# Order of value products in prompt attention, and selected plus sliding attention of the sample group in one stage

### What does this kernel compute?

```python
def _fox_attend(q, q_pos, cq, k, v, ck):
    s = jnp.einsum('bqhd,bshd->bhqs', q, k).astype(F32) * (HEAD_DIM ** -0.5)
    s = s + jnp.transpose(cq, (0, 2, 1))[..., None] - jnp.transpose(ck, (0, 2, 1))[:, :, None, :]
    mask = jnp.arange(k.shape[1])[None, :] <= q_pos[:, None]
    p = _masked_softmax(s, mask)
    return jnp.einsum('bhqs,bshd->bqhd', p.astype(v.dtype), v)

def _nsa_compress(kc, vc, w_cmp):
    B, L, D = kc.shape
    N = L // NSA_CMP_BLOCK
    blocks = lambda a: a[:, :N * NSA_CMP_BLOCK].reshape(B, N, NSA_CMP_BLOCK, D)
    kcmp = jnp.einsum('bnjd,jd->bnd', blocks(kc), w_cmp[0])
    vcmp = jnp.einsum('bnjd,jd->bnd', blocks(vc), w_cmp[1])
    cmp_end = (jnp.arange(N) + 1) * NSA_CMP_BLOCK - 1
    return kcmp, vcmp, cmp_end

def _nsa_core(q, pos, gates, kcmp, vcmp, cmp_end, ks_blk, vs_blk, kw, vw, kw_pos):
    B, Q, H, D = q.shape
    N, NS = kcmp.shape[1], ks_blk.shape[1]
    scale = D ** -0.5
    s_c = jnp.einsum('bqhd,bnd->bhqn', q, kcmp) * scale
    p_c = _masked_softmax(s_c, cmp_end[None, :] <= pos[:, None])
    o_c = jnp.einsum('bhqn,bnd->bqhd', p_c.astype(q.dtype), vcmp)
    ratio = NSA_SEL_BLOCK // NSA_CMP_BLOCK
    imp = jnp.sum(p_c, axis=1)
    imp = jnp.pad(imp, ((0, 0), (0, 0), (0, NS * ratio - N))).reshape(B, Q, NS, ratio).sum(-1)
    blk = jnp.arange(NS)
    forced = (blk[None, :] == pos[:, None] // NSA_SEL_BLOCK) | (blk[None, :] == 0)
    causal = blk[None, :] * NSA_SEL_BLOCK <= pos[:, None]
    imp = jnp.where(forced, SEL_FORCED, jnp.where(causal, imp, SEL_INVALID))
    n_top = min(NSA_TOPK, NS)
    top_val, top_idx = lax.top_k(imp, n_top)
    ks_g = jax.vmap(lambda kb, ix: kb[ix])(ks_blk, top_idx)
    vs_g = jax.vmap(lambda vb, ix: vb[ix])(vs_blk, top_idx)
    tok = top_idx[..., None] * NSA_SEL_BLOCK + jnp.arange(NSA_SEL_BLOCK)
    m_s = (top_val[..., None] >= 0.0) & (tok <= pos[None, :, None, None])
    s_s = jnp.einsum('bqhd,bqkjd->bhqkj', q, ks_g) * scale
    p_s = _masked_softmax(s_s.reshape(B, H, Q, -1), m_s.reshape(B, 1, Q, -1))
    o_s = jnp.einsum('bhqm,bqmd->bqhd', p_s.astype(q.dtype), vs_g.reshape(B, Q, -1, D))
    s_w = jnp.einsum('bqhd,bkd->bhqk', q, kw) * scale
    dist = pos[:, None] - kw_pos[None, :]
    p_w = _masked_softmax(s_w, (dist >= 0) & (dist < NSA_WINDOW) & (kw_pos[None, :] >= 0))
    o_w = jnp.einsum('bhqk,bkd->bqhd', p_w.astype(q.dtype), vw)
    return gates[..., 0:1] * o_c + gates[..., 1:2] * o_s + gates[..., 2:3] * o_w

def _nsa_sample(q, kv6, gates, w_cmp, past_kv4, win_buf):
    P, T, WB = past_kv4.shape[1], q.shape[1], win_buf.shape[1]
    full = jnp.concatenate([past_kv4.astype(kv6.dtype), kv6[:, :, :4]], axis=1)
    kcmp, vcmp, cmp_end = _nsa_compress(full[:, :, 0], full[:, :, 1], w_cmp)
    ks_blk, vs_blk = _sel_blocks(full[:, :, 2]), _sel_blocks(full[:, :, 3])
    win = jnp.concatenate([win_buf.astype(kv6.dtype), kv6[:, :, 4:]], axis=1)
    kw_pos = P - WB + jnp.arange(WB + T)
    pos = P + jnp.arange(T)
    o = _nsa_core(q, pos, gates, kcmp, vcmp, cmp_end, ks_blk, vs_blk, win[:, :, 0], win[:, :, 1], kw_pos)
    return o, win[:, -WB:]
```

### Which lines change?

```diff
--- before.py
+++ after.py
@@ -1451,9 +1451,10 @@
                             maximum(a + 1, n)
                         if s == 1 and (a, gr) in plan.turn_at:
                             turn(plan.turn_at[a, gr])
-                        back = before(a, gr, 1)
-                        if back and s % 2:
-                            weigh(back[0], 2 * back[1] + s // 2)
+                    back = before(a, gr, 1)
+                    if back:
+                        for n in range(2):
+                            weigh(back[0], 2 * back[1] + n)
             for n in range(2):
                 weigh(NJ - 1, 2 * plan.groups[-1] - 2 + n)
 
 
 
-def stage_sample_sel(nc, I, O, S, K):
-    stage_sample(nc, I, O, S, K, "sel")
-
-
-def stage_sample_win(nc, I, O, S, K):
-    stage_sample(nc, I, O, S, K, "win")
+def stage_sample_nsa(nc, I, O, S, K):
+
+    with Room(nc, "smp_nsa") as r:
+        kv, kw = r.sb("kv", [P, NB, NPAGE, 4 * HD]), r.sb("kw", [P, NB, WT, 2 * HD])
...
+        def load_pages(eng, b, half):
+            for p in range(half * HALF_, (half + 1) * HALF_):
+                page = eng.value_load(pt[0:1, b * NPAGE + p:b * NPAGE + p + 1], min_val=0, max_val=159)
+                eng.dma_start(kv[:, b, p, :], I["cache_nsa_kv"][bass.ds(page, 1), :, :].rearrange("o p n -> (o p) n")
+                              ).then_inc(loaded[half][b], 16)
...
+        @block.sync
+        def _(sp):
+            sp.dma_start(pt[:], I["page_table"]).then_inc(pt_loaded, 16)
+            sp.wait_ge(pt_loaded, 16)
+            for b in range(NB):
+                load_pages(sp, b, 0)
+            n = 0
+            for b in range(NB):
+                sp.dma_start(O["nsa_win_s"][b, 0:WIN - NT, :], I["state_nsa_win"][b, NT:WIN, :]).then_inc(stored, 16)
+                sp.dma_start(O["nsa_win_s"][b, WIN - NT:WIN, :], S["win_kv"][L + NT * b:L + NT * (b + 1), :]).then_inc(stored, 16)
+                n += 2
+            for done, src, g in ((o_cmp, ocT, G_CMP), (o_win, woT, G_WIN), (o_sel, oT, G_SEL)):
+                sp.wait_ge(done, 1)
+                sp.dma_start(group(g), src[:]).then_inc(stored, 16)
+                n += 1
+            sp.wait_ge(stored, 16 * n)
+
...
+            pool.wait_ge(pt_loaded, 16)
+            for b in range(NB):
+                load_pages(pool, b, 1)
...
+            def quarter(b):
+                return slice(TS * (b // 2), TS * (b // 2 + 1))
+
+            for b in range(NB):
+                pe.wait_ge(w_loaded[b], 16)
+                if b:
+                    pe.wait_ge(w_keys, b)
+                for t in range(WT):
+                    last = turn_(p_t[0:HD, t * P:(t + 1) * P], kw[:, b, t, 0:HD], ident[:])
+                last.then_inc(w_turned, 1)
+                pe.wait_ge(w_keys, b + 1)
+                mm(p_c[quarter(b), :], qz[0:HD, b, :, :].rearrange("d u r -> d (u r)"), kT[0:HD, 0, :],
+                   start=b % 2 == 0, stop=b % 2 == 1).then_inc(w_scored, 1)
+
+            def turn(b, g):
+                n = 2 * b + g
+                pe.wait_ge(loaded[g][b], 16 * HALF_)
+                if n >= 2:
+                    pe.wait_ge(k_done, n - 1)
+                else:
+                    pe.wait_ge(setup_out, 1)
+                for q in range(4):
+                    p = g * HALF_ + 2 * q
+                    turn_(p_x[g][0:HD, q * P:(q + 1) * P], kv[:, b, p, 2 * HD:3 * HD], ident[:])
+                    last = mm(p_x[g][HD:P, q * P:(q + 1) * P], kv[:, b, p + 1, 2 * HD:3 * HD], ident[:], start=True, stop=True)
+                last.then_inc(turned, 1)
+
+            def score(b, g):
+                pe.wait_ge(k_done, 2 * b + g + 1)
+                for half in range(2):
+                    rows = slice(half * HD, (half + 1) * HD)
+                    last = mm(p_s[quarter(b), 2 * g + half, :], qz[rows, b, :, :].rearrange("d u r -> d (u r)"), kT[rows, g, :],
...
+            def compress(b):
...
+                for g in range(4):
+                    last = mm(p_c[TS * g:TS * (g + 1), :], ind[:], prod[:, g, :, :].rearrange("p n d -> p (n d)"),
+                              start=True, stop=True)
...
+            for b in range(NB):
+                turn(b, 0)
+                turn(b, 1)
+                if b:
+                    turn_compressed(b - 1)
+                score(b, 0)
+                score(b, 1)
+                compress(b)
...
+            def weigh(out, tiles, probs, values, new):
+                for b in range(NB):
+                    at = slice(b * HD, (b + 1) * HD)
+                    for n in range(len(tiles)):
+                        q = n % 4
+                        last = mm(out[TS * q:TS * (q + 1), at], probs[:, n, quarter(b)], values(b, tiles[n]), start=n < 4,
...
+            def sum_quarters(out, src):
+                for b in range(NB):
+                    last = mm(out[0:HD, b * TS:(b + 1) * TS], src[:, b * HD:(b + 1) * HD], fold[:], start=True, stop=True)
...
+            q_src = S["feat"][R_NQ:R_NQ + GW, L:T].rearrange("(h d) t -> d h t", h=NH)
+            for half in range(2):
+                act.dma_start(qT[half * HD:(half + 1) * HD, :, :], q_src).then_inc(consts, 16)
+            for n, row in enumerate((R_KS, R_KW)):
+                act.dma_start(knT[:, n, :], S["feat"][row:row + HD, L:T]).then_inc(consts, 16)
+            for b in range(NB):
+                act.dma_start(kw[:, b, :, :], I["state_nsa_win"][b].rearrange("(t p) n -> p t n", p=P)).then_inc(w_loaded[b], 16)
+            act.dma_start(vn[:, 0, :], O["nsa_kv_s"][:, 3 * HD:4 * HD]).then_inc(consts, 16)
+            act.dma_start(vn[:, 1, :], S["win_kv"][L:T, HD:2 * HD]).then_inc(consts, 16)
+            for n in range(4):
+                for k in range(2):
+                    act.dma_start(wrep[32 * n:32 * n + 32, k * HD:(k + 1) * HD], I["nsa_cmp_w"][k]).then_inc(consts, 16)
+            for b in range(NB):
+                act.wait_ge(w_turned, b + 1)
+                if b:
+                    act.wait_ge(w_scored, b)
+                a.activation(kT[0:HD, 0, :], p_t[0:HD, :], ACT.Copy).then_inc(w_keys, 1)
...
+            for b in range(NB):
+                for g in range(2):
+                    n = 2 * b + g
+                    act.wait_ge(turned, n + 1)
+                    if n >= 2:
+                        act.wait_ge(scored, n - 1)
+                    elif n == 0:
+                        act.wait_ge(w_scored, NB)
+                    a.activation(kT[:, g, :], p_x[g][:], ACT.Copy).then_inc(k_done, 1)
+                act.wait_ge(comp_mm, b + 1)
+                if b:
+                    act.wait_ge(c_turned, b)
+                a.activation(cs[:], p_c[:], ACT.Copy).then_inc(cs_done, 1)
...
@@ -4320,7 +4699,7 @@
     "lf_rows": (NB, NPAGE * PAGE * NH), "lf_sums": (NB, NH, PAST),
 }
 STAGES = [stage_project, stage_select, stage_attend, stage_hgrn, stage_lru,
-          stage_sample_fox, stage_sample_sel, stage_sample_win, stage_sample_hgrn, stage_memory, stage_mix,
+          stage_sample_fox, stage_sample_nsa, stage_sample_hgrn, stage_memory, stage_mix,
           stage_cross, stage_sample_xa, stage_cross_out, stage_ff]
```

245 lines of the change are left out of this document (added).

### What does the profiler show before the change?

How to read it: one execution, slowest core, us unless ns; L and a number is a source line. 1 busy time by engine, 2 the same in 40 slices (tenths; PEclk the granted TensorE clock), 3 DMA queues, 4 the chain that set the end, 5 groups by cost and what they waited for, 6 DMA issues and landing times. The chain is left out here.

```text
span 4826.2 us, 52517 instructions
## 1 busy us (share of the span) xinstructions
PE 3945.5 (82%) x18602; PEld 2804.6 (58%) x18602; DVE 1974.0 (41%) x3085; ACT 1477.7 (31%) x2405; POOL 600.2 (12%) x934
## 2 busy tenths in 40 slices
PE   8999955999983653887449985567999999999997
PEld 6778833555553542555224433335888888888876
DVE  3031046666555774322212323253344344343333
ACT  3131132444444543200002213142343343343232
POOL 2010002444561001111001000010000000000000
PEclk9999957999996676755559997588999999999999
DMA  4233223110101014432244311254233333333222
GB/s 148 77 116 102 70 46 78 38 38 25 45 25 53 27 52 162 150 109 59 49 142 126 100 35 36 72 191 134 94 120 118 100 122 118 102 116 101 79 79 72
DMA packets 282379, 425.56 MB, mean 88 GB/s; under 512 B 74997, under 2 KB 172645, under 8 KB 280693
## 3 DMA queue, kind: packets, MB, share of 16 engines
q1 hardware_dynamic: 224696, 291.36, 18.8%
q0 software_dynamic: 36624, 124.08, 8.0%
q10 hardware_dynamic: 20832, 7.13, 0.6%
HBM read 340.09 MB, written 84.50 MB: 88 GB/s over the span
## 5 line engine op out<-in xcount | busy, mean ns | idle before, releaser
L2960 PE MATMUL ff_p<-ff_h,ff_wl 128*128 128x512 f32 x1024 | 403.0, 394 | 24.2 <-DVE ff_wl L3168 17.1
L3168 DVE TENSOR_TENSOR ff_wl<-ff_w_raw,ff_w 128x2048 fp32r<-128x2048 f32 x128 | 293.4, 2292 | 309.5 <-ACT ff_w L3056 308.7
L3021 PE MATMUL ff_p<-ff_w,ff_yl 128*128 128x512 f32 x1024 | 404.6, 395 | 12.4 <-DVE ff_yl L3178 9.6
L3021 PE MATMUL ff_p<-ff_wl,ff_yh 128*128 128x512 f32 x1024 | 401.6, 392 | 0.0
L3021 PE MATMUL ff_p<-ff_w,ff_yh 128*128 128x512 f32 x1024 | 401.2, 392 | 0.0
L2960 PE MATMUL ff_p<-ff_hl,ff_w 128*128 128x512 f32 x1024 | 400.8, 391 | 0.0
L2960 PE MATMUL ff_p<-ff_h,ff_w 128*128 128x512 f32 x1024 | 400.6, 391 | 0.0
L1489 ACT ACTIVATE att_e<-att_p 128x512 f32<-128x512 f32 (+3 forms) x432 | 209.8, 506 | 373.2 <-PE att_p L1378 370.4
L3056 ACT ACTIVATE ff_w<-ff_w_raw 128x2048 fp32r<-128x2048 f32 x128 | 244.6, 1911 | 150.2 <-PE ff_p L3021 113.0
L1541 DVE TENSOR_REDUCE att_mx<-att_p 128x1 f32<-128x512 f32 (+3 forms) x432 | 234.8, 574 | 130.2 <-PE att_p L1409 89.7
L3178 DVE TENSOR_TENSOR ff_yl<-ff_y,ff_yh 128x512 fp32r<-128x512 f32 x256 | 171.5, 689 | 202.2 <-ACT ff_yh L3070 202.2
(11 more groups left out here) (729 smaller groups left out, 7353.8 us busy)
## 6 DMA issues: line engine op xcount, KB each, us to landing
ff_w_raw<-in_w_ff SPq DMA_DIRECT2D x128, 1024.0 KB, 5.2
att_raw<-scratch_feat SPq DMA_DIRECT2D x72, 256.0 KB, 4.1
scratch_feat<-proj_f SPq DMA_DIRECT2D x68, 256.0 KB, 2.0
smp_fox_kv<-in_cache_fox_kv SPq DMA_DIRECT2D x64, 256.0 KB, 5.4
smp_fox_kv<-in_cache_fox_kv POOLq DMA_DIRECT2D x64, 256.0 KB, 5.8
proj_w_raw<-in_w_in POOLq DMA_DIRECT2D x24, 512.0 KB, 4.1
proj_w_raw<-in_w_in POOLq DMA_DIRECT2D x40, 256.0 KB, 4.0
proj_x<-in_x_prompt POOLq DMA_DIRECT2D x16, 512.0 KB, 4.3
```

What stands on the lines that cost most here:

```text
L2960: last = mm(p[:, bank, :], lhs(a, c), b[:, c, :], start=(c == 0 and a is wl), stop=(c == KC - 1 and a is w and b is h))
L3021: last = mm(bank, a[:, v % NY, cols], b[:, U % 2, o:o + 512], start=(q == 0 and s == 0 and a is yl), stop=(q == UB - 1 and s == 3 and a is ...
L3168: v_.tensor_tensor(wl[:, U % 2, :], w_raw[:, U % 2, :], w[:, U % 2, :].bitcast(F32), ALU.subtract).then_inc(w_lo, 1)
```

### What were the times without the change?

| | before |
|---|---|
| median of 3 | 4831.94 us |
| profiled execution | 4827.88 us |
| its span | 4826.2 us |
| mean granted clock of TensorE | 0.864 |
| TensorE busy | 3945.5 us (82%) |
| VectorE busy | 1974.0 us (41%) |
| ScalarE busy | 1477.7 us (31%) |
| GpSimd busy | 600.2 us (12%) |

### Did it help?

New time over old: 0.9578, so faster.

The changed kernel took 4624.65 us in the median of 4 runs (4619.41 to 4638.16), the kernel before 4831.42 beside it: a ratio of 0.9578, interval 0.9556 to 0.9600. The forecast was 4628. The profiled execution has a span of 4625.0 us against 4826.2, 201.2 less.

| stretch | before | after | difference |
|---|---|---|---|
| up to the attention's first load | 743.5 | 745.0 | +1.5 |
| attention | 725.9 | 676.0 | -49.9 |
| prompt HGRN and RG-LRU (unchanged) | 387.8 | 393.0 | +5.2 |
| sample FoX (unchanged) | 215.8 | 215.2 | -0.6 |
| sample selected and window | 318.3 | 158.7 | -159.6 |

The account below looks back on a forecast made before the run. TensorE was taken to bound the attention and, at half clock, the old page loop. From 4827.9 us, 44 for the attention and 159.6 for the merged stage left 4624.3; plus 4.1 for the median, 4628. Own range 4600 to 4655.

Parts of the forecast that it names:

- page loop: New sample stage, eight requests of 16 pages: first at half clock, seven at full clock, 61 us.
- behind the loop: New sample stage after the page loop: selection, weighing at 16.6 us, copies, store and end, 47.5 us together.
- Value steps together, 32 us: Attention: two value steps side by side save form changes, about 0.30 us for each of 107 pairs, 32 us.
- Shorter output wait, 16 us: Attention: the moved step waits less for VectorE to write the previous block's output, 16 us off 25.5.
- 4 us for VectorE's bursts: Attention: four scores and up to four maxima in a row make VectorE free banks late, 4 us lost.
- Rival B: Attention: the value-step change brings nothing because VectorE's bursts between scores become the wait; 4672 us, chance 9%.
- To the first matmul: New stage's start: 12.8 us of DMA issues, 5 for landing, then setup products and VectorE's work; 19.5 us.
- rival A: Page loop: the clock stays at half throughout, loop 104 us, stage 201.7; 4671 us, chance 27%.
- Pairs: Page loop: eight alternating transposes and products a request take 1.7 to 4.7 us at full clock, middle 3.2.
- Scores and compressions: Page loop at full clock, per request: scores on row halves 1.9 us, compressions on column quarters 0.85 us.
- rival C: New stage: parts of the array don't overlap and the clock stays low, stage 302 us; 4771 us, chance 6%.
- Rival D: New stage: each form change holds back the next weight load; at 1.7 us extra each, 4859 us, chance 3%.

Follow-up runs that it names:

- experiment 3: Changed kernel with the attention's two late value steps apart, one behind the third score and one behind the fourth: 4660.5 us, attention 709.8 us.
- experiment 4: Changed kernel with both value steps of the attention together, but already behind the second score: 4717.6 us, attention 775.8 us.
- Experiments 7 and 8: Changed kernel, first with ten small constant loads ahead of the window loads, 4610.9 us; then instead with page issues held until all constants landed, 4613.8 us.
- experiments 5 and 6: Changed kernel's page loop, first with four transposes then four products instead of alternating, 4613.0 us; then with products replacing those transposes, 4604.72 us.
- experiment 10: Changed kernel with all value products of the new stage on the first quarter of the array's columns instead of four in turn: 4641.4 us.
- experiment 11, e_best: Changed kernel with products for the pairs' transposes, constants ahead of the window loads and the window keys' chain opened: 4589.85 us, ratio 0.9492.
- e_wpipe: Changed kernel with the next request's window-key transposes ahead of a request's score, using a second bank and second half of kT: 4619.2 us.
- e_best2: e_best with the 16 pages of the last request issued by ScalarE's queue, two behind each copy of window keys: 4585.70 us, ratio 0.9496.
- e_products: Changed kernel with the page loop's even pages also laid down by products against the identity instead of transposes: 4604.72 us, ratio 0.9529.

### Why was the prediction right, step by step?

The time was 3 us off, the attention 6 and the new stage nothing. In the whole, the attention's extra 6 us stand against 8 us that the unchanged stretches took more, which is within their spread. And the stage came out right by luck, by terms that cancel:

| term of the stage | forecast | measured |
|---|---|---|
| to the first transpose | 19.5 | 27.5 |
| window keys | 30.7 | 28.7 |
| page loop | 61 | 68.5 |
| behind the loop | 47.5 | 34.0 |
| sum | 158.7 | 158.7 |

- **Value steps together, 32 us:** 33.8 (experiment 3). The row-by-row reading of one place in the earlier trace rows, 0.30 us a pair, held as a mean over 107.
- **Shorter output wait, 16 us:** 16.1 (experiment 3), where the output wait fell from 25.5 to 10.3 us. With the steps together too it is 3.6, but other waits are 4 us longer there. **4 us for VectorE's bursts:** 5.1, the wait of the maxima for a bank (the group of TensorE's products at L1406, after). Before, that group stood 11.3 us, none of it named for a bank.

```profile
L1406 PE MATMUL att_p<-att_kA,att_qA 128*128 128x512 f32 (+2 forms) x352 | 127.0, 361 | 15.8 <-POOLq L1270 5.5 <-DVE att_mx L1542 5.1 <-issue 3.2
```

- Rival B falls: the burst is there and costs a tenth of the gain. What the forecast left unsaid: the saving is there only with the later place (experiment 4).
- **To the first matmul:** the step that failed is "I add 5 us for landing, a choice that no row shows". The landing took 8.9 us, and the issues 16 instead of 12.8. Experiments 7 and 8 show why, and that it was avoidable. The setup between took 2.7 us where 1.7 were put in.
- **Window keys:** the chain repeats after 3.59 instead of 3.84 us; the copy is ScalarE's.
- **Page loop, clock:** as forecast, half for most of the first request and then full; rival A falls. The first request took 11.2 us instead of 13.0, because the clock rose in its scores and it has no compressed rows to transpose. **Pairs:** the step that failed is the middle of 3.2 us; it is 4.74, the bound where all sixteen changes are paid and nothing overlaps, and this 1.5 us a request is 11 us over seven requests. The first request and the other terms of a request gave some 2 us each back, which leaves the 7 that the loop was over. The Trainium skill's TensorEngine Tiling (Array Packing), Restrictions (column tiling disables the transpose mode for f32, so a pair has two kinds of pass) and its Key Properties (a change of tiling mode drains TensorE) spoke for that bound. The trace and experiments 5 and 6 agree with them, at 0.13 us a change at full clock. No row showed a transpose beside a product on other columns, and here the bound without overlap was the nearer one.
- **Scores and compressions:** 1.84 and 1.00 against 1.9 and 0.85. A score's pass of 512 columns takes some 0.85 us at half clock in the window part (two in a score), so eight one behind the other would be an estimated 3.4 us at full clock: both forms overlap. With the clock and experiment 10 that takes rival C away; only its pairs without overlap came true. Rival D falls, since no change costs above 0.2 us.
- **Behind the loop:** weighing 8.2 against 16.6 us; the term that failed is "28 of like size take 1.71 us, 0.061 each". That row stands at granted clock 0.50, and its products go to the two column halves in turn; four quarters at mostly full clock were neither. At 1.00 a pass takes 0.023 us on four quarters and 0.063 on one (experiment 10). That the last figure is near 0.061 is chance: the one is half the clock with two halves in turn, the other full clock with one quarter. The other 5 us: loop's end to the adds 7.4 (forecast 10), to the weighing 13.8 (14.2), copies 2.2 (3.5), end 2.4 (3.2), each an old row taken over with the waits that stood in it. Two slips of the sums changed nothing: the upper bound of the pairs adds up to 4.6, and rival C's stage to 305 instead of 302.
- **Pages not a bound:** right, the last page was issued at 78.7 us (2107.9) and needed at 118.8 (2148.05). With the loop some 40 us earlier it became one (experiment 11).

### What carries over to other kernels?

Count the changes of form on TensorE (score to value product, transpose to product) as a cost of their own, 0.13 to 0.16 us each here, and order the code so that like stands with like. In this attention the step had to move later for it; moved sooner, it made the stage 50 us slower than before the change. A transpose and a product on different halves of the array did not overlap here, two products did: replacing transposes by products against the identity turned 4.7 us into 1.9. When a price is taken from a row, take the row's granted clock and the parts of the array that it uses with it. Small loads that a stage's start waits for belong ahead of the big ones in their queue, above all when other queues fill the DMA engines.

### What did the runs show of the hardware that I had not expected?

The granted clock stayed at 0.50 through 18 us of TensorE without a gap (the window part of `e_wpipe`: four transposes of 128 columns, then one score on 64 rows and 32 columns of the array), and rose within 5 us of products that filled both halves. And it fell again after a short stand: in `e_best` TensorE stood 4.65 us for a page, and the scores behind it took 3.29 us where those of the other requests took 1.91. The windows around it:

```profile
2104.50:2109.00 4.50, 0.14 (x4) 0.00 (x0) 0.32 (x1) 0.60 (x1) 0.54 (x1) 0.92 0.87 302
2110.00:2116.00 6.00, 6.00 (x32) 2.29 (x30) 0.79 (x2) 0.60 (x1) 0.00 (x0) 0.58 0.33 88
```

A wait of 4.65 us so cost more than itself. The clock also fell within the weighing of the changed kernel, while TensorE had no gap there (0.53 over 3.6 us, experiment 10); from 2171 to 2175 us it had been busy 2.65 of 4. With the same code this weighing took 8.2 us at a mean of 0.79 in the changed kernel and in `e_best`, and 9.5 and 9.6 at 0.64 and 0.63 in `e_best2` and `e_products`. Waits that lower the clock may be at work in experiment 4, which left the clock of the attention at 0.94; that was not tried by itself.
